# Order of GpSimd's work in the two outer layer norms of a decoder layer: x_rest of chunks 4 and 5 ahead of the second unit's w_rest

### What does this kernel compute?

```
x <- LN0(alpha*x + 0.5*SwiGLU1(x))
h = x @ w_in             # then two kinds of attention over h
x <- LN1(alpha*x + attention @ w_out)
x <- LN2(alpha*x + 0.5*SwiGLU2(x))
x <- x + (p @ ple_proj) * sigmoid(x @ ple_gate)
```

### What does the change do?

In the outer norms GpSimd makes x_rest of chunks 4 and 5 of the first half ahead of the w_rest of unit 1, and that of chunk 6 behind it. `REST_ON_POOL` is (0, 1, 2, 4, 5, 6), so `[:5]` is chunks 0, 1, 2, 4, 5. The middle norm is left as it was.

```
                 rest_of(nxt)
-                x_rests(which, 0, REST_ON_POOL[:3])
+                x_rests(which, 0, REST_ON_POOL[:5])
                 rest_of(nxt + 1)
-                x_rests(which, 0, REST_ON_POOL[3:])
+                x_rests(which, 0, REST_ON_POOL[5:])
                 rest_of(nxt + 2)
                 x_rests(which, 1)
                 rest_of(nxt + 3)
```

### Where does the old version spend its time?

One profiled execution on the slowest core, in us unless ns is written; L12 is line 12 of the kernel. 1 busy time (PEld: TensorE's weight loads), 2 busy tenths in 40 slices (PEclk: granted clock), 3 DMA queues, 4 the chain that ended last, 5 costly groups with the idle time before them and its releaser, 6 DMA issues.

```text
span 1370.2 us, 31518 instructions
## 1 busy us (share of the span) xinstructions
PE 1313.2 (96%) x11707; PEld 1218.2 (89%) x11707; DVE 709.8 (52%) x1627; ACT 554.8 (40%) x1081; POOL 661.7 (48%) x521
## 2 busy tenths in 40 slices
PE   7999999999999999999989987989999999999998
PEld 7899999999989988987766656979999999999898
DVE  5577776100253246787798122276777772101454
ACT  3355555211262333338656420164455552111541
POOL 4245555454465655332555614744455454553642
PEclk9999999999999999999999998999999999999999
DMA  7586666966364636532299987344576668664121
GB/s 249 89 257 224 231 234 240 321 215 213 118 193 152 198 116 210 178 96 77 70 335 335 344 279 257 118 142 154 200 231 236 228 229 317 240 219 157 59 83 41
DMA packets 89025, 270.09 MB, mean 197 GB/s; under 512 B 28257, under 2 KB 28642, under 8 KB 88648
## 3 DMA queue, kind: packets, MB, share of 16 engines
q1 hardware_dynamic: 81160, 253.24, 55.1%
q0 software_dynamic: 6656, 12.60, 3.2%
q10 hardware_dynamic: 1088, 2.62, 1.7%
HBM read 259.78 MB, written 109.10 MB: 269 GB/s over the span
## 4 chain that ended last, share of the span: by engine, by line
PE 81%; DMA 7%; POOL 3%; issue 3%; ACT 2%; DVE 2%; SPq 1%; ACTq 0%; POOLq 0%; DVEq 0%
PE bank L2035 14%; PE bank L2039 13%; PE bank L2037 13%; PE bank L2104 8%; PE bank L2103 8%; PE bank L2105 8%; DMA cache_a_ring<-in_cache_a 5%; POOL w_rest L689 2%; PE bank L2127 2%; PE bank L2657 2%; PE bank L2129 1%; PE bank L2128 1%; DMA w_raw<-in_w_wi 1%; PE bank L2530 1%; PE bank L2467 1%
## 5 line engine op out<-in xcount | busy, mean ns | idle before, releaser
L689 POOL TENSOR_TENSOR w_rest<-w_raw,w_high 128x1024 fp32r<-128x1024 f32 (+2 forms) x95 | 259.9, 2736 | 358.0 <-ACT w_high L893 355.0
L893 ACT ACTIVATE w_high<-w_raw 128x1024 fp32r<-128x1024 f32 (+2 forms) x95 | 112.3, 1183 | 444.9 <-PE bank L2039 419.4
L757 POOL TENSOR_TENSOR w_operands<-w_raw,w_operands 128x512 fp32r<-128x512 f32 x128 | 173.7, 1363 | 173.1 <-ACT w_operands L937 146.1
L2035 PE MATMUL bank<-x_high,w_high 128*128 128x272 f32 x784 | 166.4, 294 | 10.7 <-DVE x_rest L1297 8.7
L2039 PE MATMUL bank<-x_high,w_rest 128*128 128x272 f32 x784 | 163.3, 290 | 0.0
L2037 PE MATMUL bank<-x_rest,w_high 128*128 128x272 f32 x784 | 163.1, 290 | 0.0
L2035 PEld LDWEIGHTS bank<-x_high,w_high 128*128 128x128 f32 x784 | 123.9, 190 | 18.3 <-POOL w_rest L689 9.1
L2035 PE MATMUL bank<-hidden_high,w_high 128*128 128x272 f32 x616 | 127.7, 288 | 0.0
L2039 PE MATMUL bank<-hidden_high,w_rest 128*128 128x272 f32 x616 | 127.5, 288 | 0.0
L2037 PE MATMUL bank<-hidden_rest,w_high 128*128 128x272 f32 x616 | 127.0, 288 | 0.0
L2037 PEld LDWEIGHTS bank<-x_rest,w_high 128*128 128x128 f32 x784 | 124.5, 191 | 0.0
(11 more groups left out here) (382 smaller groups left out, 3214.9 us busy)
## 6 DMA issues: line engine op xcount, KB each, us to landing
out_a_sample<-in_cache_a SPq DMA_DIRECT2D x73, 1344.0 KB
w_raw<-in_w_wi SPq DMA_DIRECT2D x88, 512.0 KB, 4.2
cache_a_ring<-in_cache_a SPq DMA_DIRECT2D x112, 384.0 KB, 6.3
w_raw<-in_w_wo SPq DMA_DIRECT2D x32, 704.0 KB, 5.7
w_raw<-in_w_w_in SPq DMA_DIRECT2D x26, 512.0 KB, 4.6
kv_b_pages<-in_cache_b POOLq DMA_DIRECT2D x96, 64.0 KB, 5.1
w_raw<-in_w_gate SPq DMA_DIRECT2D x8, 640.0 KB, 3.9
bias_toeplitz<-rev_bias POOLq DMA_DIRECT2D x32, 128.0 KB, 2.7
```

The source lines that it names most:

```text
L689: nc.gpsimd.tensor_tensor(rest_part(u0, i, j)[:, 0:tiles, :], RAW[:, slot, 0:tiles, :], high_part(u0, i, j)[:, 0:tiles, :].bitcast(F32), A ...
L757: out = nc.gpsimd.tensor_tensor(low, w_operand(w, i, d, o), high.bitcast(F32), ALU.subtract)
L893: nc.scalar.activation(high_part(u0, i, j)[:, 0:tiles, :], RAW[:, slot, 0:tiles, :], ACT.Copy).then_inc(S["hi_ready"], 1)
L2035: mm(banks[n][:, 0:HALF], wh, xh[n], start=start, stop=False)
```

### How long did it take before?

| what | value |
|---|---|
| median of 3 runs | 1375.38 us (1373.15 to 1379.43) |
| the profiled execution | 1372.03 us |
| its span, first to last instruction | 1370.2 us |
| TensorE matmul busy | 1313.2 us, 96% |
| GpSimd busy | 661.7 us, 48% |
| VectorE, ScalarE busy | 709.8 us, 554.8 us |
| mean granted TensorE clock | 0.987 |

### What happened to the run time?

Run time stayed within half a per cent, up by 0.28%.

| | before | after |
|---|---|---|
| median of 20 runs | 1373.7 us (1369.6 to 1379.43) | 1378.95 us (1371.83 to 1381.08) |
| the profiled execution, its span | 1372.03, 1370.2 us | 1379.85, 1378.0 us |
| mean granted TensorE clock | 0.987 | 0.980 |

The ratio of after to before is 1.0028, with a 95% interval of 1.0015 to 1.0042. On 1373.7 us that is +3.85 us (2.1 to 5.8), slower, but by less than the 0.5% that the prediction called no change. The two medians differ by more, 5.25 us, as the runs scatter over some 10 us in each kernel.

A forecast was written before the change was run, and what follows sets the result against it. TensorE, holding 81% of the chain that ended last, was taken as the bound. Order terms of +2.4 us plus +1.2 for the clock gave +3.6: 1375.6 us profiled, 1379.0 as median, range 1373.5 to 1382.5.

The forecast's parts named there:

- The gain of norm 0 is nothing.: Norm 0, chunk 4: TensorE's 1.47 us wait for x_rest only becomes a wait for rstd before the spread; gain nothing.
- What chunk 6 loses: GpSimd's w_rest starts behind x_rest 5, so TensorE starts chunk 6 later: +1.5 us in norm 0, +1.4 in norm 2.
- VectorE's x_rest 7: Norms 0 and 2: meeting w_rest, it ends some 0.55 us later; covered by TensorE's own delay, so costed at nothing.
- Norm 2 shows no such wait.: Second half: norm 0's waits for x_rest 5 and 6 vanish, giving back 0.5 us; norm 2 has none to give back.
- The order terms: Both norms without the clock: 1.5 - 0.5 + 1.4 = +2.4 us, between 0 and +3.5.
- The clock, "+1.2" in norm 0: Norm 0: TensorE standing twice slows its granted clock, +1.2 us taken, between 0 and +1.7.
- In norm 2 the slow stretch is paid already: 0 taken.: Norm 2 already had a slow-clock stretch before the change, so 0 added, between -1.7 and +1.7 us.
- Queues: The weight load on SP released by the moved w_rest, and loads behind it, come later but are read much later; nothing.
- (a): Rival: both waits for chunk 4 and norm 2's slow stretch go, nothing replaces them; 1370.6 us, chance 0.05.
- (b): Rival: no slow stretch in norm 0, norm 2's as before or gone; +0.7 to +2.4, 1376.1 to 1377.8 us, chance 0.27.
- (c): Rival: clock stays down, two slow stretches in norm 0 and one more in norm 2; +7.5, 1382.9 us, chance 0.08.
- The two sums: Total +4.1 us if norm 0 pays the whole 1.7 of clock, +2.4 if its clock stays up.

The follow-up runs named there:

- e5: Changed kernel with e3's unread products and VectorE's x_rest 7 moved behind the scaling of chunk 2 of the second half; 1385.01 us, one run.
- e7: Changed kernel with w_rest behind all six x_rest and unread products behind chunks 4 and 7; 1383.7 us, one run.
- e9: The changed kernel, unaltered, profiled a second time; 1377.8 us.
- e3: Changed kernel plus eight unread products behind chunk 4 and eight behind chunk 5 in norms 0 and 2; 1374.36 us, ratio 0.9998 to the kernel before.
- e12: The changed kernel, unaltered, profiled a third time; 1377.34 us.
- e1: Changed kernel with the new order kept in norm 0 alone, norm 2 in the old order; 1373.65 us, single run.
- e2: Changed kernel with the new order kept in norm 2 alone, norm 0 in the old order; 1376.7 us, single run.
- e10: The kernel before, unaltered, profiled a second time; 1372.11 us.

### Why the prediction came out as it did

The class and the sum came out, the sum in part by luck: two steps failed, and their errors were opposite. That the median was met within 0.1 us is luck as well. The forecast of 1379.0 stood on a median of 3 runs, 1375.38, which lies 1.7 us above that of 20, and the medians of 20 differ by 5.25 us where the ratio gives 3.85.

- **"The gain of norm 0 is nothing."** Right. Chunk 4 came at 4.78 instead of 6.12 us behind chunk 0 (4.27 instead of 6.04 in norm 2), and TensorE then stood 1.21 and 1.60 us for rstd. The spread: 6.62 in both kernels in norm 0; 6.41 against 6.51 in norm 2.
- **"What chunk 6 loses", +1.5 and +1.4.** Right in both: 8.99 - 7.58 = 1.41 and 8.90 - 7.56 = 1.34. x_rest 6 took 0.96 us, as in the middle norm.
- **VectorE's x_rest 7**, about 1.0 us instead of 0.47, 0.59: right, 0.97 and 1.08, each ending some 0.3 us behind w_rest (407.14 against 406.84 in norm 0), and hidden as said. e5 and e7 add that it was not hidden where it fell at the start of a w_rest: TensorE then waited 1.8 to 2.5 us for it. The Trainium skill (SBUF — State Buffer, "SBUF: two separate sides") says that a VectorE operation with two SBUF inputs and a GpSimd operation that reads SBUF share one port pair, and that the one which comes second is blocked until the other is done. By that rule most of the 0.97, 2.25 and 2.46 us is waiting for w_rest to end, and these rows agree: each ended 0.3 us behind its w_rest.
- **"Norm 2 shows no such wait."** This step failed. At full clock the old order does wait there, 0.65 us at one place, and the new order takes 0.94 us less from chunk 6 to the end; the profiled execution had its slow stretch in that place, and TensorE, working slowly, came too late to wait. So 0.9 was given back in norm 2 and 0.7 instead of 0.5 in norm 0. The order terms were 0.7 + 0.5 = 1.2, not 2.4. (Their upper bound was also summed wrong: with 0.55 us for each norm uncovered, 1.5 + 1.4 + 1.1 is 4.0, not 3.5.)
- **The clock, "+1.2" in norm 0.** Mis-sized, but within its bounds on the mean: 20.79 - 19.24 (mean of e9 and e3) = 1.55 us. In single executions it was 0 (e9), 1.4 (e12), 2.2 (e1) and 2.6 (after). The bound of 1.7 for one slow stretch is not a bound for a norm: after's norm 0 read 0.57 and 0.53 over 7.6 us, where the row it was taken from had 4.0 us of 0.58.
- **"In norm 2 the slow stretch is paid already: 0 taken."** This step failed too, and for the same reason as the first. The old order had a slow stretch in 2 of 4 executions and it cost 0.3 to 0.4 us, on the mean 0.2; the new one had it in 4 of 4 and it cost 1.4 to 1.9 us (20.27 to 20.75 against 18.85), on the mean 1.55. That is +1.4 where 0 stood.
- **The sum** is then 1.2 + 1.55 + 1.4, about 4.1, instead of 3.6. The prediction had too much order and too little clock.
- **Queues, "nothing".** Nothing in the runs speaks against it. From the end of norm 2 to the last instruction each of the eight profiles takes 55.7 us, to 0.1, in either order. Between the end of norm 0 and norm 2 they take 880.0 to 883.7 us, again in both orders, and a term of half a microsecond would not be seen there.
- **The rivals.** (a) fell at the spread. The forecast, (b) and (c) differ in how many slow stretches they count, and the three profiles of the kernel after show one of each; they are laid here beside the first profile of the kernel before (18.56 and 18.73), whose norm 2 had one slow stretch. e9 has none in norm 0 and one in norm 2, which is (b), and its two norms are 2.2 us longer. e12 has one in each, the forecast's case, and is 3.7 us longer. The first profile (after in the table) has two, end to end, in either norm, which is the count of (c), and is 5.3 us longer, not 7.5: the order cost less than 2.4, and the slow stretches less than 1.7 each. So (c) failed in its size and in how often it comes, not in its mechanism. Its counter-argument, that nothing stops TensorE behind chunk 6, held for the waits, but the clock was back only at about 414 us, 6 us behind chunk 6.
- **The two sums** that the prediction weighed were +2.4 and +4.1; the runs are nearer to the second, though with other terms. The second follows the rule of the Trainium skill (Perfetto Trace Analysis, Matmul Optimizations) that matmuls should run back to back, as the engine scales its power with use. The trace agrees with it in 7 of the 8 norms with the new order, and not in e9's norm 0.

Shown by runs: that each norm bears its part (e1, e2), that the loss goes when the clock is held up (e3), and that the old order waits in the second half of norm 2 at full clock (e10). The share of some 70% is worked out from these ends. Open: why the clock falls in one execution and not in another, and whether it falls more often because the wait is split or because TensorE stands longer in all (1.21 + 1.27 us in norm 0 instead of 1.47); no run separates the two.

### What carries over to other kernels?

An engine that works in a fixed order made an operand early here only by making another one late: look for what filled the time that the moved operation leaves (here x_high was not ready, so GpSimd idled), and for what the consumer waits for next. Read a slow-clock stretch together with the wait behind it: where TensorE would have waited anyway the stretch costs little, and a wait that you don't see in one profile may only be covered by it, so take two or three profiles of the kernel before as well. Trading one wait for two that are longer in sum can cost more in clock than in order, and a few products that nothing reads, put into the wait, show how much (here 4 us back to no measurable loss).

### What did the runs show of the hardware?

The granted clock is not the same from one execution of the same code to the next: with the same standstills (1.2 us for rstd and 1.3 us for x_rest 6 in all three), norm 0 of the new order read 1.00, 0.88 and 0.76 from 4 to 18 us in three profiles, and its end moved between 19.21, 20.67 and 21.87 us. With the filler inside the standstills it read 1.00 in both norms of e3. Where a wait of 1.78 to 2.52 us was left beside the filler it fell in three of four norms (e5's norm 2 and both of e7, 0.88) and not in the fourth (e5's norm 0, 1.98 us). And much of the scatter lies in code that no change here touched: in the profiles the stretch ahead of norm 0 ended at 395.1 to 399.3 us, as much as the whole effect that was measured.
